# A hybrid trunk layer on 8 cores: two column panels side by side in the PE array, and an eleventh ring place

### What is the reference?

```python
h = rmsnorm(x, norm1_w)
gates, z, xbc, dt_raw, q, k, v, u = jnp.split(h @ w_in, [...], axis=-1)
y_ssd = ssd_mixer(z, xbc, dt_raw, ...)     # conv over 4 tokens, silu, chunked scan, gate by silu(z), grouped rmsnorm
y_att = swa_sink_attention(q, k, v, sinks, rel_bias)
y_pool = pool_mixer(u, pool_w, pool_scale)
g_ssd, g_att, g_pool = jnp.split(jax.nn.sigmoid(gates), 3, axis=-1)
merged = g_ssd * (y_ssd @ w_up_ssd) + g_att * (y_att @ w_up_attn) + g_pool * (y_pool @ w_up_pool)
x = x + merged @ w_out
h = rmsnorm(x, norm2_w)
x = x + jnp.square(jax.nn.relu(h @ w_mlp_in)) @ w_mlp_out      # D_FF = 4096
return rmsnorm(x, final_norm_w)
```

### What does the change do?

Light panels are taken in pairs. The left panel of a pair goes to PSUM partitions 0 to 63, the right one to 64 to 127, with the same rows of the stationary side, so both halves hold finished sums and the copies and adds across halves are left out. Both loads of a pair are in use at once, and PLAN, the order of the loads and the list by which places come free are rewritten for that; the ring has 11 places in place of 10. The SSD and output projections run in halves of 256 columns. The attention and pooling projections are each done once, before the SSD gates. Gates, residual and hidden layer are held 128 partitions by 512. The hidden transposes are 16 of 128x128 in place of 32 of 64x128, and ScalarE squares while it copies out of PSUM. Sums of squares are added across the halves by a matmul with a doubled identity. The last two loads are issued as four blocks each, in turn, and the last down projection waits block by block.

```diff
-RING = 10
+RING = 11
...
-PLAN = [("xs", 0), ("u", 0), ("z", 0), ("xs", 1), ("u", 1), ("z", 1), ("xs", 2), ("u", 2), ("gate", 0), ("xs", 3), ("u", 3),
-        ("gate", 1), ("xs", 4), ("xs", 5), ("gate", 2), ("xs", 6), ("xs", 7), ("gate", 3), ("att", 0), ("pool", 0),
-        ("gate", 4), ("gate", 5), ("att", 1), ("pool", 1), ("ssd", 0), ("ssd", 1)]
+PLAN = [("xs", 0), ("u", 0), ("z", 0), ("z", 1), ("xs", 1), ("u", 1), ("xs", 2), ("u", 2), ("gate", 0), ("gate", 1),
+        ("xs", 3), ("u", 3), ("xs", 4), ("xs", 5), ("gate", 2), ("gate", 3), ("xs", 6), ("xs", 7), ("att", 0), ("att", 1),
+        ("pool", 0), ("pool", 1), ("gate", 4), ("gate", 5), ("ssd", 0), ("ssd", 1)]
...
+def side_by_side(left, right):
+    return list(zip(left, right))
+SIDES = {name: side_by_side(LOADS_OF[kind, n], LOADS_OF[kind, n + 1])
+         for name, kind, n in [("z", "z", 0), ("att_gate", "gate", 0), ("pool_gate", "gate", 2), ("ssd_gate", "gate", 4),
+                               ("att", "att", 0), ("pool", "pool", 0), ("ssd", "ssd", 0)]}
+SIDES["out"] = [(L_OUT, L_OUT + 1), (L_OUT + 2, L_OUT + 3)]
+UPS = [side_by_side(MLP_UP[n], MLP_UP[n + 1]) for n in range(0, N_MLP, 2)]
+DOWNS = [tuple(MLP_DOWN[n]) for n in range(N_MLP)]
+def in_order(*sides):
+    return [load for side in sides for pair in side for load in pair]
+LIGHT = [L_Q, L_Q + 1] + in_order(*(SIDES[n] for n in ("z", "att_gate", "pool_gate", "att", "pool", "ssd_gate", "ssd", "out")))
+LIGHT += in_order(UPS[0], [UPS[1][0]], [DOWNS[0]], [UPS[1][1]], [DOWNS[1], DOWNS[2]], UPS[2], [DOWNS[3], DOWNS[4]], UPS[3], DOWNS[5:])
+AFTER_XS5, AFTER_HALF, AFTER_ALL = "after_xs5", "after_half", "after_all"
+def places():
+    load = lambda *step: UNITS[UNIT_OF[step]][0]
+    free = [0, 1, 2, L_Q, L_Q + 1, load("xs", 0)] + in_order(SIDES["z"]) + [load("xs", 1), load("xs", 2)]
+    free += in_order(SIDES["att_gate"]) + [load("xs", 3), load("xs", 4), AFTER_XS5, load("xs", 6)] + in_order(SIDES["pool_gate"])
+    free += [AFTER_HALF, AFTER_HALF, AFTER_ALL, AFTER_ALL]
+    free += LIGHT[LIGHT.index(SIDES["att"][0][0]):]
+    slot_of, before, last_seen, more = list(range(RING)), [None] * RING, {}, RING
+    for n in range(RING, LOADS):
+        freed = free[n - RING]
+        if freed in (AFTER_XS5, AFTER_HALF, AFTER_ALL):
+            slot_of.append(more)
+            more += 1
+        else:
+            assert freed < n
+            slot_of.append(slot_of[freed])
+        before.append(freed)
+    assert more == RING + MORE
+    return slot_of, before
+SLOT, FREED = places()
+def times_loaded(load):
+    return 16 * SLOT[:load + 1].count(SLOT[load])
...
-        x2, x2_odd, x3, x3_n = (r.put(n, [D]) for n in ["x2", "x2_odd", "x3", "x3_n"])
-        hid_odd = r.put("hid_odd", [2, PANEL])
-        x3_odd = x2_odd
-        gates_at = take(3 * D * 4)
-        gates = at("gates", gates_at, [N_GATE, PANEL])
-        r = Region(gates_at + 3 * PANEL * 4, 3 * PANEL * 4)
+        x2, x3, x3_n = (r.put(n, [PANEL]) for n in ["x2", "x3", "x3_n"])
...
+                if n < LOADS - 2:
+                    sp.dma_start(slot(n), wstream[n]).then_inc(w_loaded[SLOT[n]], 16)
...
+            for block in range(4):
+                part = slice(block * PANEL, (block + 1) * PANEL)
+                for n in (LOADS - 2, LOADS - 1):
+                    sp.dma_start(slot(n)[:, part], wstream[n, :, part]).then_inc(last_loads[block], 16)
             for c in range(2):
-                sp.wait_ge(out_ready[c], 1)
-                sp.dma_start(out[:, c * PANEL:(c + 1) * PANEL], x3_n[0:OWN, c * PANEL:(c + 1) * PANEL]).then_inc(out_stored, 16)
+                sp.wait_ge(out_ready[0], 1)
+                sp.wait_ge(out_ready[1], 1)
+                sp.dma_start(out[:, c * PANEL:(c + 1) * PANEL], x3_n[c * OWN:(c + 1) * OWN, :]).then_inc(out_stored, 16)
...
-            def light(load, bank, x_t, k0, last, first=0):
-                pe.wait_ge(w_loaded[SLOT[load]], times_loaded(load))
-                for kk in range(4):
-                    k, h = k0 + kk, kk % 2
-                    mm = pe.matmul(ps[h * OWN:(h + 1) * OWN, bank, :], x_t[:, k, :],
-                                   slot(load)[:, kk * PANEL:(kk + 1) * PANEL], start=(k - first < 2), stop=(k > last - 2))
-                mm.then_inc(light_used, 1)
-            def panel(loads, acc, x_t):
-                acc_wait(acc)
-                for n, load in enumerate(loads):
-                    light(load, acc % 2, x_t, 4 * n, 4 * len(loads) - 1)
-            def step(kind, n, x_t):
-                panel(LOADS_OF[kind, n], ACC[kind, n], x_t)
+            def side_pair(pair, bank, x_of, ks, first=0, last=KT - 1, columns=slice(0, PANEL), done=True):
+                for load in pair:
+                    pe.wait_ge(w_loaded[SLOT[load]], times_loaded(load))
+                width = columns.stop - columns.start
+                for k in ks:
+                    for c, load in enumerate(pair):
+                        at = k % 4 * PANEL + columns.start
+                        mm = pe.matmul(ps[c * OWN:(c + 1) * OWN, bank, 0:width], x_of(k), slot(load)[:, at:at + width],
+                                       start=(k == first), stop=(k == last))
+                        if done and k == ks[-1]:
+                            mm.then_inc(light_used, 1)
+                return mm
...
+                side_pair(SIDES[name][part], ACC[name] % 2, of(x_t), range(4 * part, 4 * part + 4), last=4 * len(SIDES[name]) - 1)
...
-            panel([L_Q, L_Q + 1], A_Q, xn)
+            acc_wait(ACC["q"])
+            for n in range(2):
+                pe.wait_ge(w_loaded[SLOT[L_Q + n]], times_loaded(L_Q + n))
+                for k in range(4 * n, 4 * n + 4):
+                    for c in range(2):
+                        at = k % 4 * PANEL + c * 2 * P
+                        mm = pe.matmul(ps[c * OWN:(c + 1) * OWN, ACC["q"] % 2, 0:2 * P], xn[:, k, :], slot(L_Q + n)[:, at:at + 2 * P],
+                                       start=(k == 0), stop=(k == KT - 1))
+                mm.then_inc(light_used, 1)
...
-            step("att", 1, ya_t)
-            step("pool", 1, yp_t)
...
+            def turn_merged(h):
+                pe.wait_ge(merged, h + 1)
+                for f in range(2):
+                    at = (2 * h + f) * P
+                    mm = pe.transpose(ps[:, MERGED_BANK + h, f * P:(f + 1) * P], gates[:, GATES["ssd"], at:at + P], eye_sb[:])
...
+            acc_wait(ACC["ssd0"])
+            for n, pair in enumerate(SIDES["ssd"]):
+                mm = side_pair(pair, ACC["ssd0"] % 2, of(ys_t), range(4 * n, 4 * n + 4), columns=LEFT, done=False)
+            mm.then_inc(half_ps, 1)
+            acc_wait(ACC["ssd1"])
+            for n, pair in enumerate(SIDES["ssd"]):
+                side_pair(pair, ACC["ssd1"] % 2, of(ys_t), range(4 * n, 4 * n + 4), columns=RIGHT)
+                if n == 0:
+                    turn_merged(0)
+            upper, lower = SIDES["out"]
+            out0, out1 = ACC["out0"], ACC["out1"]
+            pe.wait_ge(merged_ready, 1)
+            acc_wait(out0)
+            side_pair(upper, out0 % 2, of(merged_t), [0, 1], columns=LEFT, done=False)
+            side_pair(lower, out0 % 2, of(merged_t), [4, 5], columns=LEFT, done=False)
+            turn_merged(1)
+            acc_wait(out1)
+            side_pair(upper, out1 % 2, of(merged_t), [0, 1], columns=RIGHT, done=False)
+            side_pair(lower, out1 % 2, of(merged_t), [4, 5], columns=RIGHT, done=False)
+            pe.wait_ge(merged_ready, 2)
+            side_pair(upper, out0 % 2, of(merged_t), [2, 3], columns=LEFT, done=False)
+            side_pair(lower, out0 % 2, of(merged_t), [6, 7], columns=LEFT, done=False).then_inc(half_ps, 1)
+            side_pair(upper, out1 % 2, of(merged_t), [2, 3], columns=RIGHT)
+            turn_x2(0)
+            side_pair(lower, out1 % 2, of(merged_t), [6, 7], columns=RIGHT)
...
+                    mm = pe.transpose(ps[:, HID_BANK + n % 2, f * P:(f + 1) * P], hid_tok[:, n % 2, f * P:(f + 1) * P], eye_sb[:])
...
-            def down(n):
-                pe.wait_ge(hid_done, n + 1)
-                for c in range(2):
-                    load = MLP_DOWN[n][c]
-                    pe.wait_ge(w_loaded[SLOT[load]], times_loaded(load))
-                    for kk in range(4):
-                        h = kk % 2
-                        mm = pe.matmul(ps[h * OWN:(h + 1) * OWN, MLP_BANK + c, :], hid_t[:, n % 2, kk, :],
-                                       slot(load)[:, kk * PANEL:(kk + 1) * PANEL], start=(n == 0 and kk < 2),
-                                       stop=(n == N_MLP - 1 and kk >= 2))
-                    mm.then_inc(light_used, 1)
+            def down(n, blocks):
+                pe.wait_ge(hid_done, n // 2 + 1)
+                own_side = slice(n % 2 * OWN, (n % 2 + 1) * OWN)
+                for block in blocks:
+                    if n == N_MLP - 1:
+                        pe.wait_ge(last_loads[block], 32)
```

(204 more changed lines are left out.)

256 lines of the change are left out of this document (89 added, 167 removed).

### Where does the old version spend its time?

How to read it: one execution, slowest core, us unless ns; L and a number is a source line. 1 busy time by engine, 2 the same in 40 slices (tenths; PEclk the granted TensorE clock), 3 DMA queues, 4 the chain that set the end, 5 groups by cost and what they waited for, 6 DMA issues and landing times.

```text
span 263.3 us, 2902 instructions; the slowest of 8 cores (256.2 to 263.5 us)
## 1 busy us (share of the span) xinstructions
PE 244.5 (93%) x1108; PEld 125.7 (48%) x1108; DVE 123.9 (47%) x211; ACT 93.6 (36%) x165; POOL 9.9 (4%) x21
## 2 busy tenths in 40 slices
PE   7369999999999999999989988999999999999990
PEld 7245778566765838677634433442323332333320
DVE  1355867789394964857275545224142201220234
ACT  3255636682508756232151364002141110110123
POOL 6100101100000000100000000000000000000000
PEclk9757979999999999999999999888888888888885
DMA  6999999999999999689999999999999999999921
GB/s 169 147 262 323 353 324 322 349 321 333 335 332 341 345 304 281 215 233 277 319 292 305 360 326 341 340 337 342 337 336 341 345 325 347 325 345 329 337 105 40
DMA packets 13133, 79.26 MB, mean 301 GB/s; under 512 B 1936, under 2 KB 2096, under 8 KB 4160
## 3 DMA queue, kind: packets, MB, share of 16 engines
q1 hardware_dynamic: 11824, 76.81, 89.2%
q0 software_dynamic: 1008, 2.16, 3.7%
q10 hardware_dynamic: 288, 0.11, 0.2%
HBM read 78.29 MB, written 0.79 MB: 300 GB/s over the span
## 4 chain that ended last, share of the span: by engine, by line
PE 79%; DMA 5%; SPq 4%; ACT 4%; DVE 4%; issue 1%; DVEq 0%; ACTq 0%
PE ps L426 31%; PE ps L757 12%; PE ps L444 6%; PE ps L446 6%; PE ps L445 6%; DMA ring<-wstream 5%; SPq L349 4%; PE ps L632 3%; PE ps L417 2%; PE ps L419 2%; PE ps L418 2%; PE ps L621 1%; PE ps L745 1%; PE ps L700 1%; DVE cacc L1044 1%
## 5 line engine op out<-in xcount | busy, mean ns | idle before, releaser
L444 PE MATMUL ps<-xh,w_parts 128*128 128x512 f32 x80 | 34.5, 431 | 6.8 <-DVE xl L1082 6.8
L446 PE MATMUL ps<-xh,w_parts 128*128 128x512 f32 x80 | 32.9, 411 | 0.0
L445 PE MATMUL ps<-xl,w_parts 128*128 128x512 f32 x80 | 32.9, 411 | 0.0
L426 PE MATMUL ps<-ring,xn 128*64 128x512 f32 x136 | 31.5, 597 | 0.0
L1031 DVE TENSOR_TENSOR w_parts<-ring,w_parts 128x1024 fp32r<-128x1024 f32 (+1 forms) x19 | 22.0, 1165 | 18.8 <-ACT w_parts L785 18.8
L1307 DVE TENSOR_TENSOR hid<-ps,hid_odd 64x512 f32<-64x512 f32 x8 | 5.5, 682 | 47.0 <-ACT hid_odd L994 47.0
L1044 DVE SCALAR_TENSOR_TENSOR cacc<-pre,vec,cacc 128x512 f32<-128x512 f32 x30 | 22.4, 751 | 6.3 <-ACT cacc L797 5.6
L426 PE MATMUL ps<-ring,h_t 128*64 128x512 f32 x88 | 24.3, 701 | 0.5 <-DVE h_t L1299 0.5
L757 PE MATMUL ps<-ring,hid_t 128*64 128x512 f32 x88 | 24.4, 705 | 0.0
L785 ACT CAST w_parts<-ring 128x1024 fp32r<-128x1024 f32 (+1 forms) x19 | 18.9, 996 | 15.0 <-DMA ring<-wstream 9.0
L444 PEld LDWEIGHTS ps<-xh,w_parts 128*128 128x128 f32 x80 | 15.9, 199 | 15.4 <-DVE xl L1082 6.7
(11 more groups left out here) (249 smaller groups left out, 305.8 us busy)
## 6 DMA issues: line engine op xcount, KB each, us to landing
ring<-wstream SPq DMA_DIRECT2D x55, 1024.0 KB, 18.2
more<-wstream SPq DMA_DIRECT2D x15, 1024.0 KB, 15.7
x_raw<-xw SPq DMA_DIRECT2D x8, 256.0 KB, 11.8
ring<-wstream SPq DMA_DIRECT2D x2, 256.0 KB, 5.0
ring<-wstream SPq DMA_DIRECT2D x1, 512.0 KB, 10.6
rel_scratch<-relv_sb POOLq DMA_DIRECT2D x2, 256.0 KB, 9.8
bias<-rel_scratch POOLq DMA_DIRECT2D x2, 192.0 KB, 9.4
poolw_sb<-poolw POOLq DMA_DIRECT2D x1, 256.0 KB, 8.9
```

The costliest lines, as they stand in the source:

```text
L426: mm = pe.matmul(ps[h * OWN:(h + 1) * OWN, bank, :], x_t[:, k, :], slot(load)[:, kk * PANEL:(kk + 1) * PANEL], start=(k - first < 2), stop ...
L444: pe.matmul(ps[:, acc % 2, :], hi, xh[:, k, :], start=(k == 0), stop=False)
L445: pe.matmul(ps[:, acc % 2, :], hi, xl[:, k, :], start=False, stop=False)
L446: return pe.matmul(ps[:, acc % 2, :], lo, xh[:, k, :], start=False, stop=(k == KT - 1))
```

### How long did it take before?

| | before |
|---|---|
| time, median of 3 | 262.77 us (262.48 to 263.46) |
| profiled execution, span of the slowest core | 263.5 us |
| profiled execution, all cores | 256.2 to 263.5 us |
| PE busy | 244.5 us, 93% of the span |
| DVE busy / ACT busy | 123.9 us / 93.6 us |
| DMA moved | 79.26 MB, 301 GB/s over the span |
| weight loads of 1 MB | 55 into ring, 15 into the added places (and the first one in parts) |
| chain that ended last, by engine | PE 79%, DMA 5%, SPq 4%, ACT 4%, DVE 4% |

### Did it help?

The kernel now needs 1.2% more time.

The changed kernel takes 265.74 us (median of 4 runs, 264.12 to 267.27), the kernel before beside it 263.12 us: a ratio of 1.012, 95% interval 1.007 to 1.017. It is 1.2% slower, where 2.1% faster was forecast. The profiled execution took 266.44 us. Ratios here leave out executions in which one die was held clearly slower than the other; two of the experiments had too few others, so they have medians only.

A forecast was written before the change was run, and what follows sets the result against it. The prediction took the weight stream to set the pace late in the kernel, with TensorE only just ahead. Its sum was 262.8 - 2 (place) - 0.5 (TensorE) - 3.2 (tail) = about 257.2 us, range 254.0 to 261.5.

The forecast's parts named there:

- One more place lets 1.05 MB more be fetched in the slow stretch: Weight stream, 11 places for 10: 3.1 us at 339 GB/s, partly eaten by places held in pairs; counted 2 us.
- The row with 245 GB/s: Profile stretch 100:120 us: the DMA engines had fallen to 245 GB/s because loads waited for places.
- Half as many hidden transposes, and less ScalarE work ahead of the norm of y: TensorE frees places earlier, ScalarE drops gate-half work before y's norm; less filler before SSD projection; 0.5 us net.
- Many other copies and adds go from ScalarE and VectorE, mostly off the path.: ScalarE and VectorE lose many copies and adds, mostly off the path; no time of its own in the sum.
- The tail: From last landing to end: one pass over 128 partitions, only a last block left; 8.3 us for 11.5, 3.2 less.
- after the last landing only the last block of two loads is left: Last down projection: only the matmuls of the last block remain after the last landing, half of 2.34 us.
- The way to the other side that I named: Pairs pause the stream one or two loads more (3.1 us each), TensorE stalls before SSD projection; about 265 us; slower 0.06.

### Why was the prediction wrong?

**The main cause.** The change puts the loads and the matmuls of panel z 1 ahead of xs 1, but keeps ScalarE's order. ScalarE makes the high part of the weights of xs 1, and in its program that stands ahead of the copy of q out of PSUM. The weights of xs 1 are in load 10 in place of load 8 and land at 55.6 us. ScalarE works its program in order, so the q copy starts at 56.6 us in place of 50.2, and TensorE waits for it 5.8 us in place of 0.8. With the q copy moved ahead of that high part, and nothing else changed, the kernel took 260.59 us, a ratio to the kernel before of 0.983, in place of 1.012. The two times come from different sets of runs, but on one chip the same move took the kernel with its last loads whole from 283.57 to 260.83 us. With z 1 moved ahead of xs 1 in the old kernel, and nothing else of the change, the same wait appeared (2.5 to 6.9 us over the cores) and the time rose to 281.75 us; even its six cores that were at the full clock from 80 to 220 us had spans of 262.0 to 269.5 us, against 253.3 to 264.5 in six of seven runs of the kernel before on that chip. Both directions agree.

**How 5 us of wait become 7.9.** The clock fell with the gap: 0.75 in 40 to 60 us, 0.82 in 60 to 80 us, where the kernel before had 1.00. At the first transpose for the SSD state, the same work done in both, TensorE was 7.9 us late. Late matmuls free places late: the 11 places were full, and the stream stood still from 112 to 120 us (5 GB/s). With the q copy moved, that stretch ran at 283 GB/s. From there part was gained back, and the residual began 3.9 us late. Some of that gain belongs to the profile of the kernel before, whose clock was 0.84 in 160 to 180 us and then 0.81, where the changed kernel had 1.00 and then 0.93.

**"One more place lets 1.05 MB more be fetched in the slow stretch ... I count 2 us."** This step failed. It took the hole in the stream as set by the number of places alone. The hole is set by how far TensorE is behind, and that had been pushed out by 7.9 us, so with 11 places it was larger than with 10 before (DMA share in 100 to 120 us 0.58 to 0.78 over the cores, before 0.74 to 0.89). With the q copy ahead, 11 places took 260.59 us on one chip and 10 took 260.91 us on another, so what the place gives once TensorE is in time is between nothing and the 3 us that a load takes. The row with 245 GB/s was also read too simply: the DMA engines were busy for 0.89 of those 20 us, so at most 2.2 us stood idle there on that core. In 112 to 120 us they were busy for 0.99 at 252 GB/s, and that lower rate was not for want of places.

**Half as many hidden transposes, and less ScalarE work ahead of the norm of y: 0.5 us net.** The transposes took 2.9 us in place of 3.9, where 2.3 were estimated. What this term is worth in time was not measured by itself.

**"Many other copies and adds go from ScalarE and VectorE, mostly off the path."** What was missed is that ScalarE's order had come onto the path: the step that failed is that the sum priced what ScalarE lost, put its order at nothing, and never asked which load each of its remaining instructions now waits for. That wait was 5.8 us in place of 0.8.

**The tail, 3.2 us less: 8.3 us from the last landing to the end in place of 11.5.** Half right. From the start of the residual to the end of the span it took 6.4 us in place of 9.1, since one pass over 128 partitions replaces two over 64: 2.7 us. But "after the last landing only the last block of two loads is left" failed. On cores 4, 6 and 7 it went so: 4 records, 1.13 us together, stood behind the last block, and from its landing to the end it took 7.7 us. On the slowest core and four others 32 records stood behind the landing that counted. On the slowest they took 9.14 us, and from that landing to the end it took 15.7 us: the last two down projections whole, since the last but one waits for its own pair of loads and the matmuls on the last blocks stand behind it. With whole loads and the q copy ahead the time was 260.83 us, with blocks 260.59: the blocks gained nothing.

**The rest to 257.2 us.** With the q copy repaired the kernel is 3 us faster than before, where 5.6 were forecast. On its slowest core TensorE waits 11.7 us for the stream near the end, so the stream's length sets the time. It had no hole left to fill there: its DMA share was 0.99 to 1.01 from 20 to 240 us. On five other cores TensorE still waits 1.1 to 2.8 us for the low part of xs 1, whose weights land later than before.

**The way to the other side that I named** (pairs hold their places too long, and TensorE stalls before the SSD projection without its filler, 265 us) has nearly the measured time, but not the cause. TensorE waited there 0.5 us for yt and 0.8 us for ys, together less than the 1.7 us before, and with pairs kept and the q copy moved the stream has no hole on the slowest core. That the forecast of 265 us lies near the measured 265.74 is luck.

**What stays open.** The changed kernel took 265.74 us in its first set of runs and 279.18 us in a later one. In the profile of the later one, cores 2 and 3 ran at a clock of 0.81 from 80 to 220 us and ended at 277.0 and 272.9 us, the others at 0.98 to 1.00 and ended at 251.8 to 262.6. Three kernels with the q wait (the changed one in that later set, the one with whole last loads, the old one with z 1 first) took over 277 us in all 16 of their runs; the three with the q copy moved did so in 1 of 19, and the kernel before on the chips of these experiments in 1 of 20. So the wait and the long low clock go together over the runs, but core by core its length doesn't decide: in that profile the core that waited longest, 9.7 us, was at 1.00 from 80 us on, and with whole last loads a core that waited 2.5 us was at 0.81. With the q copy moved and the last loads whole, TensorE of the slowest core waited 3.9 us for VectorE between 60 and 80 us, and its clock was back at 1.00 in 80 to 100 us. What in the wait brings the low clock on, and why the first set of runs was spared, no run here isolates.

### What carries over to other kernels?

When the order of loads changes, list for every in-order engine which load each instruction now waits for, and what stands behind it; a copy that another engine needs belongs ahead of work on a load that hasn't landed. A pause of TensorE early on can cost more than its length where buffers are freed by its progress (here 5 us more of wait made it 7.9 us late): look for a hole in the DMA rate some 50 us later. Time such a kernel in more than one set of runs: this one took 265.74 us in one and 279.18 in another. A load cut into blocks helps only if nothing else waits in front of its matmuls.

### What did the runs show of the hardware?

- A clock of 0.81 (four cores of the kernel before have it from 180 to 250 us, with no pause near 50 us ahead of it) stayed for 120 to 140 us from 80 us on, behind a TensorE pause of 2.5 to 7.2 us near 50 us, in three kernels. It took some cores and not others: cores 2 and 3 in one run, 6 and 7 in another, all eight in a third. The Trainium skill (TensorE: Matmul & The Clock Gate, Seeing it yourself) tells of a peak-current limit that takes a whole die to 13/16 of the clock, 81.2%. The level agrees with the 0.81 here; that it takes the whole die doesn't, since cores 0 and 1 stood at 1.00 in 100 to 120 us while cores 2 and 3 had 0.81, and the measurement decides.
- Behind waits for the stream near the end the clock fell too. In the changed kernel it was 0.53, then 0.50, the 1.2 GHz level, from 250 to 253 us. With the q copy moved, TensorE was idle from 241 to 243 us, and the clock was 1.00 in 243 to 244, 0.78 in 244 to 245 and 0.50 from 245 to 247 us. The Trainium skill (TensorE: Matmul & The Clock Gate, HAM oscillation — how this bites in real kernels) describes a clock that drops after waits for DMA and stays low for the matmuls that follow; these rows agree.
- SyncE took a median of 0.33 us to issue a 1 MB load in the kernel before and 0.36 to 0.44 us in the changed one, but 2.3 to 7.7 us for six of the eight 256 KB blocks at the end, on the slowest core, while earlier loads were still on their way. On three cores of the changed kernel one such issue (2.6 to 2.9 us) stood in the chain that ended last, but whole loads were no faster (260.83 against 260.59 us).
